# Squares on quarters of the array, packed last output weights, and moved stick-head steps in a three-layer transformer kernel

### Which function is being tuned?

```python
for l in range(2):
    h = rms_norm(x, g_pre_mix[l])                 # y = x * rsqrt(mean(x*x) + eps) * g
    q, k, v, cb, cc, cx, ga, gb = jnp.split(h @ w_in[l], splits, axis=-1)
    y_attn = band_attention(rope(q), rope(k), v, attn_sink[l]) @ w_attn_proj[l]
    y_conv = (cb * short_conv(cc * cx, conv_w[l])) @ w_conv_proj[l]
    mix = (sigmoid(ga) * y_attn + sigmoid(gb) * y_conv) @ w_out[l]
    x = x + rms_norm(mix, g_post_mix[l])
    h = rms_norm(x, g_pre_ffn[l])
    f = (silu(h @ w_gate[l]) * (h @ w_up[l])) @ w_down[l]
    x = x + rms_norm(f, g_post_ffn[l])

# the third layer
h = rmsnorm(x, norm_mix_g) * (1.0 + sc_a) + sh_a
proj = h @ w_in_2
o_a, o_b = diff_attention(...), forgetting_attention(...)
o_c = stick_breaking_attention(...)               # a = exp(log_beta + reversed cumulative sum)
o_d = native_sparse_attention(...)
x = x + gt_a * (jnp.concatenate([o_a, o_b, o_c, o_d], axis=-1) @ w_out_2)
h = rmsnorm(x, norm_ffn_g) * (1.0 + sc_m) + sh_m
x = x + gt_m * conv_ffn(h, ffn_w_up, ffn_conv_w, ffn_conv_b, ffn_w_down)
```

### What was edited?

Five things change. At the joins of the first two layers the squares of four tiles go through four matmuls with 32 output rows each, which write four different quarters of the output rows; two such rounds are summed in one bank, copied to `sqx[0]` by ScalarE, and one full matmul with the mean matrix (and a scale of 32 in the logarithm) finishes the mean, after the second chunk. In the three chunks at every join the two products that read only `HH` come first and wait for `HH` alone; VectorE writes `HL` of a tile before the residual add of the next. The rest of the output projection loads as two packed tiles of four pieces each, has no split of its own per output tile, and turns over three banks; the six early tiles turn over two banks, and the first of them begins with another tile. In the third layer the exponentials of the stick heads (`weight`) and a few other steps take other places in the list. Some splits and copies beside these take other places too.

```diff
-            out += PROJ + BESIDE + [("mixedb", o) for o in range(KT)]
+            out += PROJ + BESIDE + [("mixedb", h) for h in range(2)]
...
+MIXED_BANK = [2, 0, 1, 2, 0, 1, 2, 0]
+PART = {"mixed": (0, 6)}
...
+SPARSE_OTHER = [("mixed", 1)] + [("phi", j) for j in range(N_PHI)]
...
-    BANK[_name] = 2 if _name in THIRD else 0 if _name in BESIDE else _turn
+    BANK[_name] = 2 if _name in THIRD else int(_name in SPARSE_OTHER) if _name in BESIDE else _turn
...
-    beside = {24 + 6 * j + 4: [("vector", j)] for j in range(4)}
+    beside = {24 + 3 * j + 3: [("vector", j)] for j in range(4)}
...
+    def weights(u, q):
+        return [("weight", u, q)] if u == 1 else []
...
-        out.extend(scores(0, q) + (norm(0, q - 1) if q else []))
+        out.extend(scores(0, q) + (norm(0, q - 1) if q else []) + ([("weight", 0, q - 2)] if q > 1 else []))
         groups(3)
-    out.extend(norm(0, 3))
-    groups(12)
-    values(0, [2, 2, 4, 2, 4, 2, 4, 4, 7])
-    values(1, [1, 1, 3, 1, 3, 1, 4, 4, 8])
+    out.extend(norm(0, 3) + [("weight", 0, 2)])
+    groups(8)
+    out.append(("weight", 0, 3))
+    groups(4)
+    values(0, [2, 2, 4, 2, 4, 2, 4, 4, 6])
+    values(1, [2, 1, 3, 1, 3, 1, 4, 4, 8])
...
+            if ready_hi is not None:
+                ready_hi(k)
+                e.matmul(bank, hi, hi_x[:, k0 + k, :], start=first and k == ks[0], stop=False)
+                e.matmul(bank, lo, hi_x[:, k0 + k, :], start=False, stop=False)
+                ready(k)
+                mm = e.matmul(bank, hi, lo_x[:, k0 + k, :], start=False, stop=last and k == ks[-1])
...
+    def mean_part(v, part):
+        if part == 0:
+            take_misc("xp", v)
+            e.wait_ge(*c.at("loaded", "const"))
+        e.wait_ge(*c.at("sq_x", v, 4 * part + 3))
+        for i in range(4):
+            mm = e.matmul(m.misc[32 * i:32 * i + 32, :], m.const("mean", 32), m.sqx[i], start=part == 0, stop=part == 1,
+                          skip_group_check=True)
+        mm.then_inc(*c.up("mean_done", ("xm_part", v, part)))
+
+    def mean_of_parts(v):
+        take_misc("xm", v)
+        e.matmul(m.misc[:, :], m.const("mean", P), m.sqx[0], start=True, stop=True).then_inc(*c.up("mean_done", ("xm", v)))
...
         for k in range(KT):
             next(one)
-            if v is not None:
-                mean_of_x(v, k)
             if k >= 1:
                 next(two)
             if k >= 3:
                 next(three)
+            if v is not None and k in (3, 6):
+                mean_part(v, k // 6)
         next(two)
+        if v is not None:
+            mean_of_parts(v)
         whole(three)
...
-                yield from chunk(name, m.O2H, m.O2L, nk=6, ready=mixed_ready if name[1] == 0 else None)
+                ks = [2, 3, 4, 5, 0, 1] if name[1] == 0 else range(6)
+                yield from chunk(name, m.O2H, m.O2L, ks=ks, ready=mixed_ready if name[1] == 0 else None)
...
+    def mixed_rest(o):
+        name, b = ("mixedb", o // 4), MIXED_BANK[o]
...
+        e.wait_ge(*c.at("lo", n))
+        e.wait_ge(*c.at("acc_free", *state["acc"][b]))
...
+            e.matmul(bank, hi, m.O2BH[:, j, :], start=j == 0, stop=False)
+            e.matmul(bank, hi, m.O2BL[:, j, :], start=False, stop=False)
+            mm = e.matmul(bank, lo, m.O2BH[:, j, :], start=False, stop=j == 1)
...
     def square_x(v, k):
         e.wait_ge(*c.at("x", v, k))
-        if k > 2:
+        if v == 4 and k > 2:
             e.wait_ge(*c.at("xm_part", v, k - 3))
+        elif v < 4 and k > 3:
+            e.wait_ge(*c.at("xm_part", v, 0))
...
+    def keep_parts(v):
+        e.wait_ge(*c.at("xm_part", v, 1))
+        e.activation(m.sqx[0], m.misc[:, :], ACT.Copy).then_inc(*c.up("square", ("misc_free", "xp", v)))
...
-            whole(chunk(("q", l, j)))
+            whole(chunk(("q", l, j), split_at=3))
...
     for o in range(KT):
-        whole(chunk(("mixedb", o), lambda o=o: square_mixed(o), nk=2))
-    split_hi(N["gate2", 1])
+        if o in (0, 4):
+            split_hi(N["mixedb", o // 4] + AHEAD)
+        square_mixed(o)
...
         rope_raw(k_at(0), "k", l, 0)
-        e.wait_ge(*c.at("done", N["v", l, 0]))
-        v_raw(l, 0)
         split_lo(first + 4)
         e.wait_ge(*c.at("done", N["k", l, 1]))
         rope_raw(k_at(1), "k", l, 1)
+        e.wait_ge(*c.at("done", N["v", l, 0]))
+        v_raw(l, 0)
...
+            if before is not None:
+                write_xl(r + 1, before, gain_next(before))
             e.wait_ge(*c.at("out_normed", r, k))
             e.tensor_tensor(m.xT[:, k, :], m.xT[:, k, :], m.tmp[slot], ALU.add).then_inc(*c.up("x_new", ("x", r + 1, k)))
-            if before is not None:
-                write_xl(r + 1, before, gain_next(before))
...
     for o in range(KT):
-        whole(chunk(("mixedb", o), lambda: mixed_out(o), nk=2))
-    split_lo(N["gate2", 1])
+        if o in (2, 5):
+            split_lo(N["mixedb", o // 4] + AHEAD)
+        mixed_out(o)
...
+        if name[0] == "mixedb":
+            for i in range(4):
+                e.dma_start(m.WR[:, r, 2 * i:2 * i + 2, :], m.d["weights"][TILE["mixed", 4 * name[1] + i]][:, 6:KT, :]).then_inc(
+                    *c.up(f"landed{r}", *([("landed", place)] if i == 3 else []), by=16))
+            return
```

More of the change, by code:

```diff
@@ L91 @@
 BESIDE = ([("mixed", o) for o in range(3)] + [("phi", j) for j in range(4)] + [("mixed", o) for o in range(3, KT)])
-TILE.update({("mixedb", o): TILE["mixed", o] for o in range(KT)})
-PART = {"mixed": (0, 6), "mixedb": (6, KT)}
+MIXED_BANK = [2, 0, 1, 2, 0, 1, 2, 0]
+PART = {"mixed": (0, 6)}
 Q_TILE = {"diff": 0, "fox": 4, "stick": 8, "slc": 12, "win": 12}
@@ L111 @@
 THIRD = [("v", _l, 0) for _l in range(LAYERS)] + [("gate", _l, 1) for _l in range(LAYERS)] + [("v2", 4), ("gate2", 1)]
+SPARSE_OTHER = [("mixed", 1)] + [("phi", j) for j in range(N_PHI)]
+NSA_BANK = 1
 _turn, BANK = 0, {}
 for _name in GEMM:
-    BANK[_name] = 2 if _name in THIRD else 0 if _name in BESIDE else _turn
+    BANK[_name] = 2 if _name in THIRD else int(_name in SPARSE_OTHER) if _name in BESIDE else _turn
     if _name not in THIRD and _name not in BESIDE and not ((_name[0] in ("down", "down2") and _name[-1] < 2) or (_name[0] == "phi" and _name[1] < N_PHI - 1)):
@@ L225, in values @@
         parts = [[("turn", u, 0)], [("turn", u, 1)], [("pv", u, 0)] + scores(n, 0), second_map(n, 0) + [("turn", u, 2)],
-                 [("pv", u, 1)] + scores(n, 1) + norm(n, 0), second_map(n, 1) + [("turn", u, 3)],
+                 [("pv", u, 1)] + scores(n, 1) + norm(n, 0), second_map(n, 1) + weights(n, 0) + [("turn", u, 3)],
                  [("pv", u, 2)] + scores(n, 2) + norm(n, 1),
-                 second_map(n, 2) + [("pv", u, 3)] + pair + scores(n, 3) + norm(n, 2),
-                 second_map(n, 3) + ([("onorm", u)] if UNITS[u][0] == "diff" else []) + norm(n, 3)]
+                 second_map(n, 2) + weights(n, 1) + [("pv", u, 3)] + pair + scores(n, 3) + norm(n, 2),
+                 second_map(n, 3) + weights(n, 2) + ([("onorm", u)] if UNITS[u][0] == "diff" else []) + norm(n, 3)]
         for i, (part, gap) in enumerate(zip(parts, gaps)):
@@ L232, in values @@
             groups(gap)
+        out.extend(weights(n, 3))
         if UNITS[u][0] == "diff":
@@ L246, in second_order @@
     values(4, [1, 1, 2, 2, 2, 2, 4, 4, 8])
-    values(5, [2, 2, 3, 1, 3, 1, 3, 3, len(PROJ) * KT - at[0] - 18])
+    values(5, [2, 2, 3, 1, 3, 1, 2, 5, len(PROJ) * KT - at[0] - 19])
     values(6, [3, 1, 3, 1, 3, 1, 2, 2, 2], {0: [("kp", 0)], 2: [("kp", 1)], 4: [("kp", 2)]})
@@ L389, in __init__ @@
         self.bo32, self.bo64 = self.AUX[:, AUX2["bo32"]:AUX2["bo32"] + P], self.const("bo64", P)
+        self.sqx = [self.tmp[2], self.tmp[3], self.tmp[4], self.SQA]
         self.ROPE = [sb(f"ROPE{i}", [P, 2, S], offset=r0 + (KT * (i + 1) - 2) * S * 4) for i in range(4)]
@@ L468, in late, with chunk @@
             state["late"].pop(0)()
-    def chunk(name, hi_x, lo_x, k0=0, nk=KT, ready=None, ks=None):
+    def chunk(name, hi_x, lo_x, k0=0, nk=KT, ready=None, ks=None, ready_hi=None):
         n, b, several = N[name], BANK[name], name[0] in ("down", "down2", "phi")
@@ L485, in chunk @@
                     state["acc"][b] = tile
-            if ready is not None:
+            if ready is not None and ready_hi is None:
                 ready(k)
             hi, lo = m.WH[:, s, k, :], m.WL[:, r, k, :]
-            if name[0] == "phi":
+            if ready_hi is not None:
[4 more added lines that the diff above has]
+                mm = e.matmul(bank, hi, lo_x[:, k0 + k, :], start=False, stop=last and k == ks[-1])
+            elif name[0] == "phi":
                 e.matmul(bank[:, 0:P], hi, m.KPHL[:, k0 + k, :], start=first and k == 0, stop=False)
@@ L522, in three_chunks @@
                 next(three)
+            if v is not None and k in (3, 6):
+                mean_part(v, k // 6)
         next(two)
+        if v is not None:
+            mean_of_parts(v)
         whole(three)
     def h_ready(*stage):
```

(64 more changed lines are left out.)

### What does the profiler show before the change?

The page is one execution under the profiler, slowest core; times in us unless marked ns, Lnnn a source line. Parts: engine busy times, 40 slices in busy tenths (PEclk is TensorE's granted clock), DMA queues, the critical chain, the costliest instruction groups (busy, mean ns, idle before and its releaser), DMA issues. The chain is left out here.

```text
span 2562.1 us, 29119 instructions
## 1 busy us (share of the span) xinstructions
PE 2465.8 (96%) x11017; PEld 1892.7 (74%) x11017; DVE 1386.4 (54%) x2471; ACT 924.4 (36%) x1583; POOL 165.6 (6%) x131
## 2 busy tenths in 40 slices
PE   8999999999999999999999999999889988899999
PEld 6766788868888777667887788887555655688887
DVE  5666555465554467665554555445655564655532
ACT  3344322242222233543223332322555553433321
POOL 0010000101110000000001111100000000000000
PEclk9999999999999999999999999999899999899999
DMA  4222233323333422122333233343211121233332
GB/s 154 80 60 65 75 123 122 109 83 119 120 115 125 138 74 78 59 66 91 117 117 104 91 113 117 115 140 115 65 56 59 64 64 31 85 98 93 97 119 87
DMA packets 69642, 243.46 MB, mean 95 GB/s; under 512 B 8278, under 2 KB 9558, under 8 KB 69504
## 3 DMA queue, kind: packets, MB, share of 16 engines
q1 hardware_dynamic: 66240, 234.44, 29.7%
q10 hardware_dynamic: 2432, 3.41, 0.4%
q0 software_dynamic: 832, 3.75, 0.4%
HBM read 238.12 MB, written 2.13 MB: 94 GB/s over the span
## 5 line engine op out<-in xcount | busy, mean ns | idle before, releaser
L493 PE MATMUL bank<-HH,WH 128*128 128x512 f32 x2088 | 863.0, 413 | 32.2 <-DVE HL L1421 24.5
L495 PE MATMUL bank<-HH,WL 128*128 128x512 f32 x2088 | 820.9, 393 | 0.0
L494 PE MATMUL bank<-HL,WH 128*128 128x512 f32 x2088 | 820.1, 393 | 0.0
L1395 DVE TENSOR_TENSOR WL<-WR,WH 128x1024 fp32r<-128x1024 f32 (+2 forms) x401 | 493.1, 1230 | 372.2 <-ACT WH L901 372.1
L901 ACT ACTIVATE WH<-WR 128x1024 fp32r<-128x1024 f32 (+2 forms) x401 | 415.6, 1037 | 635.3 <-PE bank L495 532.2
L493 PEld LDWEIGHTS bank<-HH,WH 128*128 128x128 f32 x2088 | 396.3, 190 | 171.4 <-issue 95.7
L494 PEld LDWEIGHTS bank<-HL,WH 128*128 128x128 f32 x2088 | 396.5, 190 | 85.2 <-issue 12.0
L495 PEld LDWEIGHTS bank<-HH,WL 128*128 128x128 f32 x2088 | 395.3, 189 | 85.1
L493 PE MATMUL bank<-FH,WH 128*128 128x512 f32 x528 | 206.6, 391 | 0.0
L495 PE MATMUL bank<-FH,WL 128*128 128x512 f32 x528 | 205.7, 390 | 0.0
L494 PE MATMUL bank<-FL,WH 128*128 128x512 f32 x528 | 205.5, 389 | 0.0
(11 more groups left out here) (289 smaller groups left out, 2713.0 us busy)
## 6 DMA issues: line engine op xcount, KB each, us to landing
WR<-in_weights SPq DMA_DIRECT2D x433, 512.0 KB, 3.6
WR<-in_weights SPq DMA_DIRECT2D x8, 384.0 KB, 3.1
xT<-in_x SPq DMA_DIRECT2D x8, 256.0 KB, 6.9
out_x<-xT ACTq DMA_DIRECT2D x8, 256.0 KB, 3.9
WINN<-bias_vectors POOLq DMA_DIRECT2D x1, 1824.0 KB, 7.0
ROPE<-ROPE ACTq DMA_DIRECT2D x80, 16.0 KB
STRIP<-bias_vectors POOLq DMA_DIRECT2D x1, 1024.0 KB, 7.0
WR<-in_weights SPq DMA_DIRECT2D x8, 128.0 KB, 2.2
```

Of the source, the lines that this page charges most:

```text
L493: e.matmul(bank, hi, hi_x[:, k0 + k, :], start=first and k == ks[0], stop=False)
L494: e.matmul(bank, hi, lo_x[:, k0 + k, :], start=False, stop=False)
L495: mm = e.matmul(bank, lo, hi_x[:, k0 + k, :], start=False, stop=last and k == ks[-1])
L1395: e.tensor_tensor(m.WL[:, r, k0:k1, :], m.WR[:, r, k0:k1, :], m.WH[:, s, k0:k1, :].bitcast(F32), ALU.subtract).then_inc(*c.up("split_lo", ...
```

### How long did it take before?

| what | before |
|---|---|
| time, median of 3 runs | 2564.13 us (2563.07 to 2564.67) |
| the profiled execution's own time | 2563.87 us |
| its span | 2562.1 us |
| mean granted TensorE clock | 0.985 |
| TensorE busy | 2465.8 us, 96% of the span |
| VectorE, ScalarE, GpSimd busy | 1386.4, 924.4, 165.6 us |
| TensorE idle until `HL` at the joins of the first two layers (L1421) | 24.5 us, 4 times |
| TensorE idle until `HL` at the joins of the third layer (L1722) | 7.7 us, 2 times |
| TensorE idle until the bank of `mixedb` is free (L2081) | 6.8 us, 5 times |
| TensorE idle until the bank of `mixed` is free (L1833) | 4.0 us, 3 times |
| TensorE idle until the sum of squares on GpSimd (L2145) | 4.2 us, once |
| spacing of successive fast matmuls of 512 columns at full clock (chain of waits) | 0.23 us |

### What happened to the run time?

New time over old: 0.9981, so close to no change.

The changed kernel takes 2556.97 us (median of 20 runs) and the kernel before 2564.29 us (median of 20). The ratio is 0.9981, with a 95% interval of 0.9975 to 0.9988: 0.19% faster, 7 us, where 31 us were forecast.

The account below looks back on a forecast made before the run. TensorE, busy for 96% of the span, was taken to bound the kernel. About 16 us at four joins, 10 us at the last output weights and 5 us from the third term made 31 us: 2533 us, range 2518 to 2550 us.

Parts of the forecast that it names:

- The four joins: Joins of the first two layers: quarter matmuls and an earlier start save about 16 us together.
- 3.5 + 0.8 - 0.5: Each join: 3.5 us from less mean work, 0.8 us from starting earlier, less 0.5 us for the late mean.
- a round: Mean at the joins: four quarter matmuls overlap and cost as much as one mean step, about 0.85 us.
- The early start: Joins: high-half products start before the low half is written, itself written before the residual add; 0.8 us a join.
- The last output weights: First of their matmuls to the mean's second half: 25.9 us falls to some 15 us, set by GpSimd's adds; 10 us saved.
- The third layer: Earlier start at two joins, output projection banks and places in the stick heads: about 5 us, the least certain.
- a way to 2571 us: Quarters run one after another, about 5 us more a join; new waits eat 10 us; slower by over 0.2%: 0.04.

### Why the gain was a quarter of the forecast

**The main cause.** The forecast was 2533 us, 31 us below the kernel before; the changed kernel took 2556.97 us, 7 us below it. The change also moves one cut of weights: in the eight query chunks of each of the first two layers, ScalarE rounds the weights of a coming chunk after it has issued four small transfers, no longer ahead of them. The prediction counted what the change does to the joins, to the last output weights and to the third layer, and had no term for the cuts and copies that move beside them, which puts these at nothing. That step failed. With this one line put back, the changed kernel took 2533.09 us in place of 2556.97 us, 0.9896 of the kernel before; with this one line moved in the kernel before, that kernel took 22 us longer (ratio 1.0086). In the changed kernel's trace the four issues take 2.63 us (67.12 to 69.75 us), and the cut starts only behind the last of them, at 69.85 us. Behind them stand the cut (1.06 us), VectorE's low part (1.23 us), two rotary steps and the next chunk's rotary step, on which the next issues wait: a ring of 7.0 us for a chunk that TensorE does in 5.44 us. Eight chunks fall 8 x 1.56 = 12.5 us behind in a layer, 25 us in both, as an estimate. Counted from the end of the joins, this stretch took 544.3 us in place of 523.2 us in both layers together, 21.1 us more. TensorE's waits grew by 15.3 us there: 4.9 us until the rotary step has emptied a bank, where there were none, and 13.8 us in place of 3.4 us before the attention scores, some way after the place that causes them. A part of the rest is a lower clock behind the two long waits (last section). That spare banks and work done ahead took up the other 4 us of the 25 us is not shown.

The Trainium skill says in DMA: Bandwidth & Descriptors, section Issuing engines are not separate DMA queues, that starting a transfer costs time on the sequencer of the engine that starts it, usually small beside the transfer. The trace agrees that it costs time, 0.66 us an issue here, and shows that for the order of work on an engine it isn't small: four of them are two and a half cuts.

**The four joins, 16 us forecast.** They are 11.4 us shorter in the changed kernel's trace (149.4 to 138.0 us). The mechanism held, the size didn't; the forecast's own terms, 3.5 + 0.8 - 0.5 = 3.8 us a join, make 15.2 us, not 16. That four products with 32 output rows would overlap was read off products with 64 rows; they do, as the timeline of the changed kernel shows:

```profile
17.10 0.40 PE L505 MATMUL bank<-HL,WH 128*128 128x512 f32 x1
...
17.42 0.63 PE L528 MATMUL bank<-SCR,CO 128*32 128x512 f32 x3
17.44 0.62 PE L528 MATMUL bank<-QS,CO 128*32 128x512 f32 x1
...
18.42 0.50 PE L502 MATMUL bank<-HH,WH 128*128 128x512 f32 x1
```

The four matmuls start within 0.03 us (each has two records), and from the last fast product to the next one there pass 1.32 us, of which 0.23 us are the fast product's own. All eight rounds are alike, 1.31 or 1.32 us. So a round costs 1.09 us; the forecast had 0.85 us. The Trainium skill, TensorE: Matmul & The Clock Gate, section Part 3: Packing small matmuls — row/col tiling, says that outputs on distinct groups of 32 partitions let such matmuls run at once. This trace agrees, with four starts within 0.03 us. With the late cut put back to its old place, the four joins took 146.2 us with the old mean and 138.3 us with the quarters: 7.9 us for the quarters, where the forecast came to about 3 us a join, 12 us. The dearer rounds are 8 x 0.24 = 1.9 us of the difference. And TensorE now waits inside the joins, 3.7 us in nine waits of 0.2 to 0.9 us (for the next tile's high half, for weights or for a bank), where the kernel before waits once a join, at its start, and the forecast allowed 0.5 us a join: a part of the freed time is spent on waiting for the next tile. The early start was forecast at 3.2 us in all and measured at 3.2 us (149.4 us in the kernel before less 146.2 us).

**The last output weights, 10 us forecast.** From their first product to the second half of the mean there pass 16.7 us in place of 25.9 us: 9.2 us. This term was right. The wait for the bank of the rest is gone, and what is left is the wait of 3.84 us for the sum of squares on GpSimd, as before (4.25 us). TensorE in the kernel after:

```profile
2169.20 0.39 PE L913 MATMUL bank<-O2BH,WH 128*128 128x512 f32 x1
...
2184.08 2.04 PE L661 MATMUL bank<-QS,CO 128*128 128x512 f32 x2 [3.84 <-POOL QS L2217]
2185.92 1.62 PE L663 MATMUL bank<-SCR,CO 128*128 128x512 f32 x2
```

**The third layer, 5 us forecast as the least certain.** It is 5.5 us shorter up to the last output weights, and the stage after the mean another 1.9 us. With the late cut put back it is 11.1 us shorter than in the kernel before (367.2 to 356.1 us); the program of this layer is the same there, and the clock is higher (last section). Which of its moved steps does it was not tried.

**The sum.** The measured gains, 11.4, 9.2, 5.5 and 1.9 us, make 28 us, near the 31 us of the forecast; less the 21.1 us of the ring they leave 7 us. With the late cut put back, and so without the ring, the kernel took 2533.09 us, and the forecast of 2533 us was in effect one for that kernel. A part of this agreement is luck: there the joins gained 11.1 us in place of 16, and the third layer 11.1 us in place of 5, two misses of opposite sign. The forecast also named a way to 2571 us, which is nearer to the measured time, but for other reasons: quarters that run one after another, and new waits that eat the gain of the last output weights. Neither came.

### What carries over to other kernels?

When a diff moves a step on an engine that also issues transfers, follow the loop that the step is part of: add up issue, step, what the other engine does with it, and what the next issue waits for, and hold the sum against the time that the bounding engine takes for one turn. A ring that is longer than that turn sets the pace although every engine in it idles. A loss of this kind shows up late, at the next place where lead runs out (here at the attention scores), so compare two traces by stages and look ahead of the wait for the engine that fell behind. And price every hunk of a diff, the one-word ones too: one argument took back three quarters of what the others gained (21.1 of 28 us).

### What did the runs show of the hardware that was not expected?

In this kernel four issues of 16 KB transfers hold up what stands behind them on ScalarE for 2.63 us, 0.66 us each, as long as 2.5 cuts of 128 by 1024 elements.

The 6.9 us waits cost more than their length. The first ends at 96.78 us. From there to the sixth fast product behind it pass 3.88 us in the changed kernel:

```profile
96.78 1.65 PE L609 MATMUL bank<-KT,ZQ 64*128 64x384 f32 x4 [6.92 <-DVE ST L1630]
...
100.66 0.63 PE L512 MATMUL bank<-HH,WL 128*128 128x512 f32 x1
```

The same work took 2.11 us in the kernel before:

```profile
89.55 0.92 PE L572 MATMUL bank<-KT,ZQ 64*128 64x384 f32 x4 [0.21 <-DVE ST L1562]
...
91.66 0.39 PE L495 MATMUL bank<-HH,WL 128*128 128x512 f32 x1
```

In the window from 94 to 103 us, which holds the end of the wait and what follows, the granted clock was 0.62 (a part of it at 1.2 GHz in place of 2.4), while the kernel before has 1.00 from 91 to 100 us. The changed kernel's stretches, columns as the view of windows gives them (us, busy time and instructions of TensorE, its weight load, VectorE, ScalarE, GpSimd; granted clock; DMA share, GB/s):

```profile
94.00:103.00 9.00, 6.22 (x17) 3.48 (x18) 6.87 (x19) 3.34 (x9) 0.00 (x0) 0.62 0.02 4
...
2094.50:2106.00 11.50, 11.50 (x52) 8.02 (x51) 3.19 (x7) 5.58 (x12) 0.00 (x0) 0.55 0.12 36
```

The same two places in the kernel with the cut put back:

```profile
91.00:100.00 9.00, 7.51 (x34) 5.04 (x33) 7.80 (x19) 4.93 (x15) 0.00 (x0) 1.00 0.18 41
...
2070.10:2081.60 11.50, 9.45 (x64) 7.07 (x60) 7.19 (x20) 6.55 (x17) 0.00 (x0) 1.00 0.11 36
```

The second pair is the third layer, at the same step of the same program, after a wait of 2.0 us in both: 0.55 in one execution and 1.00 in the other. Half the speed over most of 11.5 us is worth about 5 us, an estimate from the two clocks, near the 5.5 us by which the third layers differ. It may not be chance: with the value copy put back, where the late cut stays, this step has 0.55 as well, and with the cut and the old mean put back 1.00. Why the clock fell in two of these executions and not in the other two the runs don't show.
